# Model norms by per-token sums of four columns, spread by matmuls of a repeated column with the identity, and a new order of the first chunks

### Which function is being tuned?

```python
def rms_norm(x, g):
    y = x * lax.rsqrt(jnp.mean(x * x, axis=-1, keepdims=True) + NORM_EPS)
    return y * g

c_act = silu(c)
for l in range(DEPTH):                       # 2
    sh1, sc1, gt1, sh2, sc2, gt2 = split(c_act @ ada_w[l] + ada_b[l], 6)
    h = rms_norm(x, norm1_g[l]) * (1 + sc1) + sh1
    x = x + gt1 * token_mixer(h, ...)        # w_in: h @ (1024 x 6816), attention, convolution, gates, w_o
    #   in it: o_b = rms_norm(o_b, diff_subln_g) * (1 - lambda_init)
    h = rms_norm(x, norm2_g[l]) * (1 + sc2) + sh2
    x = x + gt2 * conv_gated_mlp(h, ...)
return rms_norm(x, final_g)
```

### What does the change do?

A model norm's sums are made per token: the squares are the weights of the product, two columns of ones are what moves, so that tokens lie on the partitions and `ST[:, 0:4]` holds two sums, each twice. Root and reciprocal act on 128x4. Two products, of one column repeated 128 times with the identity, then spread the result over all partitions into `ST[:, 256:512]`, where the scaling reads it; they stand behind two of the four modulation steps. The sub-norm's spread is made in the same way: four products in place of a masked copy on VectorE and one product. At the start the norm's sums come ahead of the first group products, and `first_chunk` and `collect` stand in another order.

```diff
 def root(l, which):
-    act.activation(rdev[:, 0:T], ST[:, 0:T], ACT.Sqrt, bias=eps[:, :], scale=1.0 / D).then_inc(st_read, 1)
+    act.activation(rms_t[:, :], ST[:, 0:4], ACT.Sqrt, bias=eps[:, :], scale=1.0 / D).then_inc(st_read, 1)
...
-            group_evict(0)
             root(0, 0)
+            group_evict(0)
...
+def invert(l, which):
+    dve.wait_ge(st_read, FREE + l * len(ST_USES) + (1, 9)[which])
+    dve.reciprocal(rms_t[:, :], rms_t[:, :]).then_inc(rms_ready, 1)
+    dve.wait_ge(rms_spread, 2 * l + which + 1)
...
 def norm(l, which):
-    dve.wait_ge(st_read, FREE + l * len(ST_USES) + (1, 9)[which])
-    link(dve.reciprocal(rdev[:, 0:T], rdev[:, 0:T]))
+    invert(l, which)
     for k in range(DT + 2):
         if k < DT:
-            dve.scalar_tensor_tensor(xn[:, k, :], xT[:, k, :], gs[:, which, k:k + 1], rdev[:, 0:T], ALU.mult,
+            dve.scalar_tensor_tensor(xn[:, k, :], xT[:, k, :], gs[:, which, k:k + 1], ST[:, T:2 * T], ALU.mult,
                                      ALU.mult).then_inc(xn_ready, 1)
...
 if n in (18, 23):
-    link(dve.reciprocal(rtok[:, :], rtok[:, :]))
-    dve.tensor_tensor(rdev[:, :].rearrange("p (j t) -> p j t", j=4),
-                      ident.unsqueeze(1).broadcast_to([P, 4, P]),
-                      rtok[:, 0:8:2].unsqueeze(2).broadcast_to([P, 4, P]), ALU.mult).then_inc(sub_diag, 1)
+    dve.reciprocal(rtok[:, :], rtok[:, :]).then_inc(sub_inv, 1)
...
+def squares_turned(k, first=False, last=False):
+    for a in range(2):
+        ins = pe.matmul(ST[:, 2 * a:2 * a + 2], buf[:, k, a * P:(a + 1) * P], ones[:, 0:2],
+                        start=first and a == 0, stop=last, skip_group_check=True)
+    return ins
...
 def norm_sum(l, which):
     for k in range(DT):
         after(sq_ready, l * 2 * DT + which * DT + k + 1)
-        ins = pe.matmul(ST[:, 0:T], ones[:, :], buf[:, k, :], start=(k == 0), stop=(k == DT - 1))
+        ins = squares_turned(k, first=k == 0, last=k == DT - 1)
     ins.then_inc(st_full, 1)
+
+def spread_rms(l, which):
+    after(rms_ready, 2 * l + which + 1)
+    for a in range(2):
+        ins = pe.matmul(ST[:, T + a * P:T + (a + 1) * P], rms_t[:, 2 * a:2 * a + 1].broadcast_to([P, P]), ident,
+                        start=True, stop=True, skip_group_check=True)
+    ins.then_inc(rms_spread, 1)
...
 elif use in ("SPREAD0", "SPREAD1"):
-    after(sub_diag, l * 2 + int(use[6]) + 1)
+    after(sub_inv, l * 2 + int(use[6]) + 1)
     free(l, st_read, ST_USES, use)
-    pe.matmul(ST[:, :], ones[:, :], rdev[:, :], start=True, stop=True).then_inc(st_full, 1)
+    for j in range(4):
+        ins = pe.matmul(ST[:, j * P:(j + 1) * P], rtok[:, 2 * j:2 * j + 1].broadcast_to([P, P]), ident,
+                        start=True, stop=True, skip_group_check=True)
+    ins.then_inc(st_full, 1)
...
+            norm_sum(0, 0)
             group_products(0, 0)
+            spread_rms(0, 0)
             group_products(0, 1)
-            norm_sum(0, 0)
             after(x_ready, DT)
             collect(0)
             group_products(1, 0)
             group_products(1, 1)
+            first_chunk(0, 0)
             collect(1)
-            first_chunk(0, 0)
+            group_products(2, 0)
             first_chunk(0, 1)
-            group_products(2, 0)
             group_products(2, 1)
             first_chunk(1, 0)
             collect(2)
             group_products(3, 0)
             first_chunk(1, 1)
+            first_chunk(0, 2)
             group_products(3, 1)
-            first_chunk(0, 2)
+            first_chunk(1, 2)
             collect(3)
-            first_chunk(1, 2)
             first_chunk(0, 3)
             first_chunk(1, 3)
...
                         norm_sum(l, 1)
                         for a in range(ADA_GAP, ADA_CHUNKS):
                             ada_step(l, a)
+                            if a == ADA_GAP + 1:
+                                spread_rms(l, 1)
...
                     norm_sum(l + 1, 0)
                     for a in range(ADA_CHUNKS, ADA_CHUNKS + ADA_PART):
                         ada_step(l, a)
+                        if a == ADA_CHUNKS + 1:
+                            spread_rms(l + 1, 0)
```

More of the change, by code:

```diff
@@ L301, in trunk_kernel @@
         rtok = sb("rtok", [P, 8])
+        rms_t = sb("rms_t", [P, 4])
         first = ExitStack()
@@ L398, in trunk_kernel @@
         s_vec_rest, s_vtr_rest, s_vt_rest = sem("vec_rest_in"), sem("vec_rest_turned"), sem("vecs_rest_made")
-        scale_ready, rms_ready = sem("scale_ready"), sem("rms_inverted")
+        scale_ready, rms_ready, rms_spread = sem("scale_ready"), sem("rms_inverted"), sem("rms_spread")
         v_link, p_link = sem("v_link"), sem("p_link")
@@ L405, in trunk_kernel @@
         roped, nb_ready, w_ready = sem("roped"), sem("nb_ready"), sem("w_ready")
-        sub_diag = sem("sub_diag")
+        sub_inv = sem("sub_inverted")
         o_hi, sub_hi, sub_lo = sem("o_hi"), sem("sub_hi"), sem("sub_lo")
@@ L854, in _ @@
                 evict_first(l)
+            root(0, 0)
             group_evict(0)
-            root(0, 0)
             high(0, 0)
@@ L981, in group_norm @@
                 for k in (2 * g, 2 * g + 1):
-                    dve.scalar_tensor_tensor(xn[:, k, :], xT[:, k, :], gs[:, 0, k:k + 1], rdev[:, 0:T], ALU.mult,
+                    dve.scalar_tensor_tensor(xn[:, k, :], xT[:, k, :], gs[:, 0, k:k + 1], ST[:, T:2 * T], ALU.mult,
                                              ALU.mult).then_inc(xn_ready, 1)
@@ L1302, in flush_vectors @@
                 link(dve.scalar_tensor_tensor(gs[:, 0, :], mod[:, DT:2 * DT], 1.0, vec[:, V_N1:V_N1 + DT], ALU.add, ALU.mult))
-            dve.wait_ge(st_read, FREE + 1)
-            dve.reciprocal(rdev[:, 0:T], rdev[:, 0:T]).then_inc(rms_ready, 1)
+            invert(0, 0)
             dve.wait_ge(s_vt, 1 + LAYERS)
-            dve.wait_ge(rms_ready, 1)
             group_norm(0)
@@ L1788, in turned @@
                         ins.then_inc(out_turned, 1)
[L1790 to L1795, removed]
             for k in range(DT - 2):
```

### What does the profiler show before the change?

One profiled execution on the slowest core, in us unless ns is written; L12 is line 12 of the kernel. 1 busy time (PEld: TensorE's weight loads), 2 busy tenths in 40 slices (PEclk: granted clock), 3 DMA queues, 4 the chain that ended last, 5 costly groups with the idle time before them and its releaser, 6 DMA issues.

```text
span 993.5 us, 18813 instructions
## 1 busy us (share of the span) xinstructions
PE 965.8 (97%) x7795; PEld 909.8 (92%) x7795; DVE 760.6 (77%) x1138; ACT 519.6 (52%) x728; POOL 18.1 (2%) x23
## 2 busy tenths in 40 slices
PE   5999999999999999999999999999999999999997
PEld 3799899999888999999989989999988899999997
DVE  3459899976686788889885799999658578888734
ACT  3384456557345566654255644665744455565432
POOL 5000000000000000000000000000000000000001
PEclk9899999999999999999999999999999999999999
DMA  9976364556693556957994534444769445555551
GB/s 315 325 236 218 106 196 154 190 188 234 233 335 128 171 182 199 339 170 276 395 335 128 168 105 136 152 132 136 237 229 356 155 150 190 170 185 171 197 170 43
DMA packets 140979, 202.05 MB, mean 203 GB/s; under 512 B 3416, under 2 KB 114148, under 8 KB 140900
## 3 DMA queue, kind: packets, MB, share of 16 engines
q1 hardware_dynamic: 140564, 200.68, 60.2%
q10 hardware_dynamic: 336, 0.21, 0.1%
HBM read 199.83 MB, written 1.05 MB: 202 GB/s over the span
## 4 chain that ended last, share of the span: by engine, by line
PE 88%; DVE 7%; DMA 1%; issue 1%; ACT 1%; SPq 1%; DVEq 0%; ACTq 0%
PE PB L1460 19%; PE PB L1462 18%; PE PB L1461 18%; PE PB L1483 2%; PE SC L1460 2%; PE SC L1462 2%; PE SC L1461 2%; PE PB L1484 2%; PE PB L1485 2%; DVE wL L964 2%; DVE buf L1073 1%; PE MI L1413 1%; DMA ada_pre<-in_ada_w 1%; PE ST L1520 1%; PE OB L1462 1%
## 5 line engine op out<-in xcount | busy, mean ns | idle before, releaser
L1460 PE MATMUL PB<-hH,wH 128*128 128x256 f32 x1360 | 389.8, 287 | 0.0
L964 DVE TENSOR_TENSOR wL<-raw,wH 128x2048 fp32r<-128x2048 f32 (+3 forms) x152 | 323.2, 2127 | 85.6 <-ACT wH L676 81.3
L1462 PE MATMUL PB<-hH,wL 128*128 128x256 f32 x1360 | 384.8, 283 | 0.0
L1461 PE MATMUL PB<-hL,wH 128*128 128x256 f32 x1360 | 384.7, 283 | 0.0
L676 ACT ACTIVATE wH<-raw 128x2048 fp32r<-128x2048 f32 (+3 forms) x152 | 268.4, 1782 | 118.4 <-DMA raw<-in_w_down 53.1
L1460 PEld LDWEIGHTS PB<-hH,wH 128*128 128x128 f32 x1360 | 260.6, 192 | 6.9 <-issue 6.6
L1461 PEld LDWEIGHTS PB<-hL,wH 128*128 128x128 f32 x1360 | 260.7, 192 | 0.8 <-issue 0.7
L1462 PEld LDWEIGHTS PB<-hH,wL 128*128 128x128 f32 x1360 | 260.6, 192 | 0.0
L1073 DVE SCALAR_TENSOR_TENSOR buf<-G,vec,buf 128x256 f32<-128x256 f32 x240 | 98.2, 479 | 0.3
L1262 DVE SCALAR_TENSOR_TENSOR ups<-PB,vec,ups 128x254 f32<-128x254 f32 (+1 forms) x176 | 72.7, 475 | 19.7 <-ACT ups L835 19.6
L835 ACT ACTIVATE ups<-PB,vec 128x256 f32<-128x256 f32 x88 | 44.9, 561 | 27.5 <-PE PB L1462 19.8
(11 more groups left out here) (282 smaller groups left out, 1690.6 us busy)
## 6 DMA issues: line engine op xcount, KB each, us to landing
raw<-in_w_in SPq DMA_DIRECT2D x48, 1024.0 KB, 5.4
raw<-in_w_up SPq DMA_DIRECT2D x44, 1024.0 KB, 5.1
ada<-in_ada_w SPq DMA_DIRECT2D x40, 1024.0 KB, 8.6
raw<-in_w_down SPq DMA_DIRECT2D x22, 1024.0 KB, 5.0
ada_pre<-in_ada_w SPq DMA_DIRECT2D x8, 1024.0 KB, 13.5
raw<-in_w_o SPq DMA_DIRECT2D x8, 1024.0 KB, 8.5
raw<-in_w_out_diff SPq DMA_DIRECT2D x4, 1024.0 KB, 5.5
raw<-in_w_out_conv SPq DMA_DIRECT2D x4, 1024.0 KB, 6.7
```

Of the source, the lines that this page charges most:

```text
L964: dve.tensor_tensor(wL[s][:, 0:size], raw[s][:, 0:size], wH[s][:, 0:size].bitcast(F32), ALU.subtract).then_inc(w_lo[s], 1)
L1460: pe.matmul(out, a, xh(k), start=first and k == 0, stop=False, skip_group_check=True)
L1461: pe.matmul(out, a, xl(k), start=False, stop=False, skip_group_check=True)
L1462: ins = pe.matmul(out, b, xh(k), start=False, stop=last and k == kt - 1, skip_group_check=True)
```

### What were the times without the change?

| | |
|---|---|
| time, median of 3 runs | 995.46 us (994.81 to 996.46) |
| the profiled execution: time, span | 995.31 us, 993.5 us |
| PE busy | 965.8 us (97%) |
| DVE busy | 760.6 us (77%) |
| ACT busy | 519.6 us (52%) |
| PE's share of the chain that ended last | 88% |
| granted clock of PE, mean of the span | 0.992 |
| granted clock, 27 to 29 us / 33 to 35 us | 0.50 / 1.00 |

### Faster or slower?

Slower: a run takes 1.1% more time than it did.

The changed kernel takes 1005.77 us (1004.60 to 1008.65), the kernel before, beside it, 995.79 us: 1.0106 of it, with a 95% interval of 1.0089 to 1.0123. The prediction was 996.4 us, range 993.8 to 998.2.

A forecast was written before the change was run, and what follows sets the result against it. TensorE, busy for 97% of the span, was taken to bound the kernel. Norms and sub-norm spreads together +1.2 us, the start +0.1 us: 995.46 + 1.3, rounded down for an earlier clock to 996.4 us, range 993.8 to 998.2 us.

The forecast's parts named there:

- Later norms: Three norms after a layer half: +0.3 us for each of two second norms, +0.15 us for layer 1's first norm.
- The start: First chunks and collections: -1.9 us from an earlier chunk, +1.5 us open behind the last collection, group 1's wait; net +0.1 us.
- The gain of 1.9 us: At the start: the earlier first chunk fills an idle 0.72 us and may bring TensorE's clock back sooner, -1.9 us.
- The open way from the last collection to group 3's first product: At the start: no chunk follows the last collection, so its 2.28 us until the next low part lie open, +1.5 us.
- an earlier clock: Reason given for rounding the sum 995.46 + 1.3 down to 996.4 us.
- 2.40 us from the sums to the first scaled column: At a norm before the change: the first scaled column began at 315.80, 2.40 us behind the sums.
- The strongest way to slower: New waits at the start keep the clock at half some 5 us more: 999 us; slower by over 0.2% had chance 0.15.
- The sub-norm spreads: Four sub-norm spreads: eight short instructions in place of two long ones, +0.1 us each.
- The work taken off VectorE: At the norms: VectorE loses 0.69 us each time, off the path; its gain is hidden by TensorE's order.

### Why was the prediction wrong?

The change cost 10 us (995.79 to 1005.77, ratio 1.0106, interval 1.0089 to 1.0123) where 996.4 us was forecast. The main cause is TensorE's clock, which falls to 1.2 GHz in places where it had stood at 2.4. Two parts of the change bring that about, each without the other: sums made of products that move two columns, and waits that the new order of the first chunks opens. With 128 columns moved in the sums and the old order put back the rest of the change took 996.77 us, 1.0011 of the kernel before.

**Later norms, forecast +0.75 us for three: measured +6.6 us in the profile. This step failed.** The prediction counted what is issued: 0.2 us for more instructions, and a spread that starts behind two modulation steps. That sum is right at full clock: with 128 columns moved the three stretches grew by 0.28, 0.15 and 0.31 us, against forecasts of 0.3, 0.15 and 0.3. What was left out is what the narrow products do to the clock. In the changed kernel the granted clock stood at 0.50 from 802 to 804 us, behind 32 sum instructions whose 128x128 weight loads kept the engine's row full; two modulation steps took 2.63 us instead of 1.92, the spread 1.23 instead of 0.71. With only the later norms (and the sub-norm spreads) new the kernel took 1001.22 us beside 994.68. The same instructions in the same number and order, with 128 columns instead of two, kept the clock at 1.00, so the moved columns are the cause, not the idle time, the spread's place or the form per token. The prediction took the weight-load pace of the narrow product from a row of before (0.95 us for eight) and never asked what a stretch of such products does; before, a norm's sums moved 256 columns, and narrow products came eight at a time, or twelve in the last norm.

The size of this loss is not steady. The narrow sums of a later norm stand in nine places of three profiles (the changed kernel, the one with only the later norms new, the one with the old order): seven stretches grew by 1.5 to 1.9 us and two by 3.2 and 3.3, in those two with the clock down before the sums had ended.

The Trainium skill's page "TensorE: Matmul & The Clock Gate", Part 1, "What's actually happening", says that "the default state is throttled, and activity releases the throttle". The long wait at the start agrees: behind 2.12 us without work the clock stood at 0.50, and it came back to 1.00 under unbroken products. At the norms TensorE's row read 2.00 of 2.00 us busy, and the clock fell where the products moved two columns and stayed where they moved 128.

**The start, forecast +0.1 us: measured +6.9 us in the profile. This step failed in three terms.**
- The gain of 1.9 us from a chunk that fills the idle 0.72 us ahead of collection 1 and brings the clock back sooner did not come. The half clock was read as coming after that gap, but it was there before it: the two products at 22.79 us, behind a wait of 1.66 us for a transfer, already took 1.93 us instead of 1.07. And the chunk's own low part was not ready: with the order alone changed TensorE waited 2.50 us for it, and collection 1, which had been ready to run at 25.44, began at 28.76. The clock was still at 0.50 at 36 to 37 us, where it had been back at 1.00 since 33.
- The open way from the last collection to group 3's first product was forecast at +1.5 us. The wait came as foreseen (2.12 us instead of 0.74), but behind it the clock fell: 10 products in 2 us instead of 19. With only this half of the order changed the kernel took 998.53 us, 3.4 more than before. The eight narrow products of the collection stand directly ahead of this wait, and no run parts the two.
- The sums put first were given no cost. With two columns moved they ran at half pace, 6.99 us against 4.12 with 128, and made collection 0 5.1 us late. How much of that is left depends on the order: the late transposes, which end the start, began at 55.26 us before, at 55.57 and 56.46 with the old order (128 and two columns), and at 59.58 and 62.19 with the new one. So the narrow sums cost 0.9 us there with the old order and 2.6 with the new.

In the changed kernel itself the 6.9 us are 4.1 up to the last work ahead of group 3's wait, 1.4 by the wait and 1.4 behind it.

The forecast of 996.4 also took 0.4 us off its own sum (995.46 + 1.3) for an earlier clock. No run shows such a gain. Its 2.40 us from the sums to the first scaled column are 2.34 by the rows (315.80 less 313.46), which changes nothing.

The order alone cost 6.0 us (1000.72 beside 994.68). It and the later norms alone (+6.5) add up to more than the measured 10.0: the medians of so few runs are uncertain, as executions of one kernel lie 3 to 6 us apart, and in the profiled execution, which is the slowest, 6.9 and 6.6 do add up to the 13.4 of the span.

**The strongest way to slower** named 999 us by a half clock that lasts at the start. It had the right engine and property, but only one of the two places, and only a 0.15 chance.

**The sub-norm spreads, forecast +0.4 us for four: measured between nothing and 0.3 us for two.** Eight short instructions took 1.06 us where two long ones took 1.02. The stretch with two of the spreads took 254.50 us against 254.59 before, but 254.92 in two other kernels that have them. The work taken off VectorE brought nothing either, as forecast: it was off the path.

Open: the 1.7 us that remain with both causes out (interval 0.2 to 2.1). In that kernel's profiled execution, one of its slowest, the span is 2.7 us longer than before: 0.3 at the start, 0.3 from there to the first later norm, 0.7 in the three norms, and 1.2 between the two norms of layer 1, where the clock stood at 0.52 from 625 to 628 us behind a wait of 1.31 us that the kernel before had as well (1.32 us) without a fall. Whether the change has a part in that fall is not shown, and no run isolates the rest. How the first half of the order splits into waiting and clock was not tried by itself.

### What carries over to other kernels?

Before moving a reduction to "weights from the data, a few columns of ones", look at what surrounds it: eight narrow products between wide ones left the clock at 1.00 here, a stretch of 32 of them put it down and made the work behind pay. Moving more columns costs almost nothing when the weight load sets the pace (3.74 us against 3.63) and is a cheap test of the theory. When products are reordered, check for each wait whether something else still stands between its cause and its use; a wait of 2 us on TensorE can cost more than its own length, as here 1.4 us more of waiting was followed by 1.4 us lost at the lower clock. And a shorter chain on another engine is worth nothing while its result enters at a fixed place in TensorE's order.

### What did the runs show of the hardware?

- TensorE's clock fell from 1.00 to 0.50 with no idle time, behind 32 instructions of 128x2, and did not with 128x128 (0.50 against 1.00 in the window behind the sums). In two places it fell during them: the 32 took 4.66 us (changed kernel, layer 1's first norm) and 4.38 us (old order, layer 0's second norm) instead of 3.63.
- Sums at the very start took 6.99 us with two columns and 4.12 with 128; the granted clock is shown as 1.00 for both, so in the first 20 us the pace of the instructions says more than that column.
- A wait of 2.12 us was followed by the lower clock in all four kernels that had it ahead of group 3; 0.74, 0.85 and 0.59 us at the same place were not.
- The same wait ahead of the same work need not end alike: behind 1.66 us the clock fell in the kernel before (22.8 us) and behind 1.65 us, with only the order of later items changed, it did not; behind 1.31 us it fell in one kernel (625 us), behind 1.32 us in the kernel before it did not. What decides it is not shown.
